# The input projection of a decoder step: one fp32 product, or three rounded products over two token halves

## What was changed

The tokens are taken in two halves (1,024 prompt tokens; then 1,024 prompt and 64 sampled tokens, in parts of 384, 384 and 320), and all 20 weight columns are loaded once for each half. ScalarE rounds every tile of x and every weight column to float32r and VectorE (x) or GpSimd (weights) subtracts, so that each product becomes three: high x high, weight high x token low, weight low x token high. Four tiles of x are turned ahead of the products, the other thirteen between products of four parts (`X_TURNS`). The convolution is done for each half, with two accumulators and 30 columns carried over; its steps in the first half are cut into two of 512 tokens. SyncE issues the loads and the stores in one order; q and k are stored whole only for the sampled tokens.

```diff
--- before.py
+++ after.py
@@ -90,7 +90,11 @@
 TAPS = 31
 PAST = TAPS - 1
 EXT = PAST + NEW
-UW = PAST + SEQ + NSEQ * EXT
+HALF = SEQ // 2
+HT = HALF // P
+WIDE = HALF + TAIL
+PADDED = HALF + P
+PARTS = (((0, 512), (512, 512)), ((0, 384), (384, 384), (768, 320)))
 
 
...
-            def products(u, c):
-                s, n = CHUNKS[c][0], used(c)
-                for k in range(KT):
-                    mm = nc.tensor.matmul(bank[c][:, 0:n], wcol[u][:, k, :], xT[:, k, s:s + n],
-                                          start=(k == 0), stop=(k == KT - 1))
-                mm.then_inc(acc_ready, 1)
...
-            def keep_x(u, tile, column):
-                act.wait_ge(xt_ready, 2 * tile + 1)
-                nc.scalar.copy(xT[:, 0:4, ds(column, P)],
-                               bank[2 * u][:].rearrange("p (k t) -> p k t", k=4)).then_inc(xt_act, 1)
...
+        x_high, x_low = sb("xT_high", [P, KT, WIDE], F32R), sb("xT_low", [P, KT, WIDE], F32R)
+        xin = [sb(f"xin{s}", [P, D]) for s in range(4)]
+        wcol, w_high, w_low = two("wcol", [P, KT, P]), two("w_high", [P, KT, P], F32R), two("w_low", [P, KT, P], F32R)
+        units = [sb(f"glu{i}", [P, PAST + HALF + NSEQ * EXT]) for i in range(H)]
+        gate, conv, feat = two("glu_gate", [P, WIDE]), two("conv_sum", [P, PADDED]), two("feat", [P, PADDED])
+        feat_high, feat_low = two("feat_high", [P, HALF]), two("feat_low", [P, HALF])
+        rows = two("rows", [P, HT + 1, P])
...
+        column = lambda c: (c - QF) * P if c >= QF else c // 2 * P + (4 * C - c % 2 * C)
+        X_TURNS = {(0, 0): {1: 4, 3: 5, 5: 6, 7: 7}, (NC - 1, 1): {0: 8, 3: 9, 7: 10},
+                   (NC, 0): {1: 11, 4: 12, 7: 13}, (NC, 1): {1: 14, 4: 15, 7: 16}}
+        X_NEEDED = {(0, 0): 4, (0, 1): 8, (NC, 0): 11, (NC, 1): 14, (NC, 2): 17}
+        SETUP, LAST_ROWS = 2, NC + KF
...
+            def load_x(t):
+                wait(sp, x_turned, 2 * (t - 4) + 2)
+                sp.dma_start(xin[t % 4][:], g.x_prompt[t * P:(t + 1) * P, :]).then_inc(x_in[t % 4], 16)
+
+            def load_w(j):
+
+                wait(sp, w_split, j - 1)
+                sp.dma_start(wcol[j % 2][:], w_v[:, :, column(j % NC):column(j % NC) + P]).then_inc(w_in[j % 2], 16)
+
+            def store_conv(half, i):
+                n = half * H + i
+                sp.wait_ge(conv_step, 2 * TAPS * (n + 1))
+                at, w = (HALF, TP - HALF) if half else (0, HALF)
+                sp.dma_start(g.convT[i][:, at:at + w], conv[n % 2][:, 0:w]).then_inc(conv_out[n % 2], 16)
...
+            def turn_x(t):
+                pe.wait_ge(x_in[t % 4], 16 * (t // 4 + 1))
+                n = P if t < QT else TAIL
+                if t == HT:
+                    pe.wait_ge(state_kept, 3)
+                for half in range(2):
+
+                    wait(pe, x_split, 2 * (t - 1) + half + 1)
+                    for k in range(4):
+                        kk = 4 * half + k
+                        mm = nc.tensor.transpose(bank[4 + half][:, k * P:k * P + n], xin[t % 4][0:n, kk * P:(kk + 1) * P],
+                                                 g.ident[0:n, 0:n])
+                    mm.then_inc(x_turned, 1)
...
+            pe.wait_ge(zeroed, H + 4)
+            for t in range(4):
+                turn_x(t)
+            before = None
+            for j in range(2 * NC):
+                u = j % 2
+                if j == SETUP:
+                    turn_setup()
+                if j == LAST_ROWS:
+                    turn_last()
+                pe.wait_ge(w_split, j + 1)
+                for p, (s, n) in enumerate(PARTS[j // NC]):
+                    b = bank[(first(j) + p) % 4][:, 0:n]
+                    if (j, p) in X_NEEDED:
+                        pe.wait_ge(x_split, 2 * X_NEEDED[j, p])
+
+                    wait(pe, kept, first(j) + p - 3)
+                    for k in range(KT):
+                        nc.tensor.matmul(b, w_high[u][:, k, :], x_high[:, k, s:s + n], start=(k == 0), stop=False)
+                        nc.tensor.matmul(b, w_high[u][:, k, :], x_low[:, k, s:s + n], start=False, stop=False)
+                        mm = nc.tensor.matmul(b, w_low[u][:, k, :], x_high[:, k, s:s + n], start=False,
+                                              stop=(k == KT - 1))
+                        if k == KT - 1:
+                            mm.then_inc(acc_ready, 1)
+                        if k in X_TURNS.get((j, p), {}):
+                            turn_x(X_TURNS[j, p][k])
+                    if before is not None and has_rows(before[0]):
+                        turn_rows(*before)
+                    before = (j, p)
+            turn_rows(*before)
...
+            def keep_x(t):
+                n, at = (P if t < QT else TAIL), t % HT * P if t < QT else HALF
+                if t >= HT:
+                    act.wait_ge(acc_ready, first(NC - 1) + 1 if t < 11 else first(NC))
+                for half in range(2):
+                    act.wait_ge(x_turned, 2 * t + half + 1)
+                    nc.scalar.copy(x_high[:, 4 * half:4 * half + 4, at:at + n],
+                                   bank[4 + half][:].rearrange("p (k t) -> p k t", k=4)[:, :, 0:n]).then_inc(x_cast, 1)
+
+            def cast_w(j):
+                act.wait_ge(w_in[j % 2], 16 * (j // 2 + 1))
+
+                wait(act, acc_ready, first(j - 1) if j >= 2 else 0)
+                nc.scalar.copy(w_high[j % 2][:], wcol[j % 2][:]).then_inc(w_cast, 1)
...
+            def feature_free(j):
+
+                c, u = j % NC, j % 2
+                if c >= QF + 2 or j >= NC:
+                    old = j - 2 if c >= QF + 2 else j - NC + VF - QF + 2
+                    if has_parts(old):
+                        act.wait_ge(low_ready, part_no(old) + 1)
+                    if has_rows(old):
+                        act.wait_ge(rows_turned, turn_no(old, len(PARTS[old // NC])))
+                else:
+                    act.wait_ge(state_turned, 3)
+                if j >= NC:
+                    wait(act, tail_out[u], 16 * ((c - QF) // 2) if c < VF else 16 * H)
+                if has_parts(j):
+                    wait(act, high_out[u], 16 * (part_no(j) // 2))
+
+            def keep_feature(j, p, b):
+                s, n = PARTS[j // NC][p]
+                u, m = j % 2, min(n, HALF - s)
+                if p == 0:
+                    feature_free(j)
+                if has_parts(j):
+                    nc.scalar.copy(feat_high[u][:, s:s + m].bitcast(F32R), b[:, 0:m])
+                nc.scalar.copy(feat[u][:, s:s + n], b[:, 0:n]).then_inc(kept, 1)
+
+            def keep_rows(j, p):
+                n, u = turn_no(j, p), j % 2
+                s, w = PARTS[j // NC][p]
+                tiles = -(-w // P)
+                if p == 0:
+                    r = j % NC - KF
+                    wait(act, rows_out[u], r // 2 * 16 if j < NC else H * 16 + r // 2 * 32)
+                act.wait_ge(rows_turned, n + 1)
+                nc.scalar.copy(rows[u][:, s // P:s // P + tiles, :],
+                               bank[6 + n % 2][:, 0:tiles * P].rearrange("p (t f) -> p t f", f=P)).then_inc(rows_kept, 1)
...
+            def split_x(t):
+                n, at = (P if t < QT else TAIL), t % HT * P if t < QT else HALF
+                for half in range(2):
+                    dve.wait_ge(x_cast, 2 * t + half + 1)
+                    nc.vector.tensor_tensor(x_low[:, 4 * half:4 * half + 4, at:at + n],
+                                            bank[4 + half][:].rearrange("p (k t) -> p k t", k=4)[:, :, 0:n],
+                                            x_high[:, 4 * half:4 * half + 4, at:at + n], ALU.subtract
+                                            ).then_inc(x_split, 1)
+
+            def convolve(half, i):
+                n = half * H + i
+                at = 2 * TAPS * n
+                acc = conv[n % 2]
+                dve.wait_ge(glu_ready, n + 1)
+
+                wait(dve, conv_out[n % 2], n // 2 * 16)
+                for j in range(TAPS):
+                    for what in range(2):
+                        if j:
+
+                            dve.wait_ge(conv_step, at + 2 * j + what - 1)
+                        if half == 0:
+                            s = what * 512
+                            src, to = units[i][:, s + j:s + j + 512], acc[:, s:s + 512]
+                        elif what == 0:
+                            src, to = units[i][:, j:j + HALF], acc[:, 0:HALF]
+                        else:
+                            src, to = sample(i, j, j + NEW), by_seq(acc[:, HALF:WIDE])
+                        if j == 0:
+                            nc.vector.tensor_scalar(to, src, taps[:, i, 0:1], bias[:, i:i + 1], ALU.mult, ALU.add
+                                                    ).then_inc(conv_step, 1)
+                        else:
+                            nc.vector.scalar_tensor_tensor(out=to, in0=src, scalar=taps[:, i, j:j + 1], in1=to,
```

(238 more changed lines are left out.)

178 lines of the change are left out of this document (30 added, 148 removed).

## What the kernel has to compute

```python
def in_projection(x, w_in):
    b, s, _ = x.shape
    p = jnp.einsum("bsd,de->bse", x, w_in)
    q = p[..., :QK_WIDTH].reshape(b, s, N_HEADS, 2 * HEAD_DIM)
    k = p[..., QK_WIDTH:2 * QK_WIDTH].reshape(b, s, N_HEADS, 2 * HEAD_DIM)
    v = p[..., 2 * QK_WIDTH:2 * QK_WIDTH + ATTN_WIDTH].reshape(b, s, N_HEADS, V_DIM)
    glu_a, glu_b = jnp.split(p[..., 2 * QK_WIDTH + ATTN_WIDTH:], 2, axis=-1)
    return q, k, v, glu_a * jax.nn.sigmoid(glu_b)
...
def conv_module(u, prev, w_dw, b_dw, ln_g, ln_b):
    ext = jnp.concatenate([prev.astype(u.dtype), u], axis=1)
    y = lax.conv_general_dilated(
        ext, w_dw[:, None, :].astype(u.dtype), window_strides=(1,), padding="VALID",
        dimension_numbers=("NWC", "WIO", "NWC"), feature_group_count=CONV_CH)
    y = jax.nn.silu(layer_norm(y + b_dw, ln_g, ln_b))
    return y, ext[:, -(CONV_WIDTH - 1):]
...
def decoder_layer(x, conv_prev, attend, lam_init, w_in, ...):
    b, s, _ = x.shape
    q, k, v, u = in_projection(x, w_in)
    lam = diff_lambda(lam_q1, lam_k1, lam_q2, lam_k2, lam_init)
    o = rms_norm(attend(q, k, v, lam), subln_g) * (1.0 - lam_init)
    c, conv_state = conv_module(u, conv_prev, w_dw, b_dw, conv_ln_g, conv_ln_b)
    mix = jnp.concatenate([o.reshape(b, s, ATTN_WIDTH), c], axis=-1) @ w_o
    x = layer_norm(DEEPNORM_ALPHA * x + mix, ln1_g, ln1_b)
    ffn = moe_ffn(x, w_router, b_router, w_gate, w_up, w_down, w_sh_gate, w_sh_up, w_sh_down)
    x = layer_norm(DEEPNORM_ALPHA * x + ffn, ln2_g, ln2_b)
    return x, k, v, conv_state
```

## The kernel as it stood

| what | us |
|---|---|
| time of the kernel, median of three runs | 4207.95 |
| profiled execution, span | 4206.8 |
| TensorE products busy, whole span | 3690.5 (88%) |
| VectorE busy, whole span | 2153.5 (51%) |
| ScalarE busy, whole span | 1617.4 (38%) |
| GpSimd busy, whole span | 1345.6 (32%) |
| products of the projection, line 198, x1600, busy | 595.5 |
| convolution steps, line 358, x240, busy | 314.6 |

### Its profile

The page is one execution under the profiler, slowest core; times in us unless marked ns, Lnnn a source line. Parts: engine busy times, 40 slices in busy tenths (PEclk is TensorE's granted clock), DMA queues, the critical chain, the costliest instruction groups (busy, mean ns, idle before and its releaser), DMA issues. The chain is left out here.

```text
span 4206.8 us, 67735 instructions
## 1 busy us (share of the span) xinstructions
PE 3690.5 (88%) x21000; PEld 2518.2 (60%) x21001; DVE 2153.5 (51%) x4082; ACT 1617.4 (38%) x3323; POOL 1345.6 (32%) x1087
## 2 busy tenths in 40 slices
PE   7999995888879988969965879999999999999991
PEld 4444443666646656647853556667676666667660
DVE  1700995777755545536873235544444443443446
ACT  1011111666644434436631134433333433333433
POOL 0112210000033333323324744444444444444444
PEclk9999997999989989989977989999999999999996
DMA  3003335333089999983315469987888977787886
GB/s 112 20 24 146 138 97 125 71 80 68 2 322 408 409 381 374 401 351 107 106 53 176 137 207 253 275 238 196 218 225 227 268 170 192 190 209 176 230 203 192
DMA packets 362907, 818.10 MB, mean 194 GB/s; under 512 B 32665, under 2 KB 212121, under 8 KB 327383
## 3 DMA queue, kind: packets, MB, share of 16 engines
q0 software_dynamic: 121760, 487.71, 38.3%
q1 hardware_dynamic: 240958, 327.91, 24.8%
HBM read 659.79 MB, written 156.10 MB: 194 GB/s over the span
## 5 line engine op out<-in xcount | busy, mean ns | idle before, releaser
L1750 POOL DMA_INDIRECT y_s<-y_rows,scatter_now x322 | 546.4, 1697 | 414.2 <-DVE scatter_now L1938 231.4
L1815 PE MATMUL y_ps<-down_w,hiddenT 128*128 (+1 forms) x1416 | 639.9, 595 | 1.3 <-DVE y_rows L1939 1.3
L1824 PE MATMUL gate_up_ps<-gu_high,x_highT 128*128 128x512 f32 x1416 | 573.7, 405 | 31.6 <-DVE x_lowT L1914 21.5
L198 PE MATMUL p_bank<-xT,wcol 128*128 128x512 f32 (+1 forms) x1600 | 595.5, 532 | 2.6 <-ACT rows L300 1.1
L1826 PE MATMUL gate_up_ps<-gu_high,x_lowT 128*128 128x512 f32 x1416 | 557.5, 394 | 0.0
L1825 PE MATMUL gate_up_ps<-gu_low,x_highT 128*128 128x512 f32 x1416 | 555.8, 392 | 0.0
L198 PEld LDWEIGHTS p_bank<-xT,wcol 128*128 128x128 f32 x1600 | 280.1, 192 | 301.0 <-issue 298.1
L1815 PEld LDWEIGHTS y_ps<-down_w,hiddenT 128*128 128x128 f32 x1416 | 256.0, 191 | 257.8 <-issue 257.5
L1742 POOL DMA_INDIRECT x_rows<-x_s,gather_now x179 | 179.7, 1004 | 583.5 <-DVE gather_now L1908 525.0
L1920 DVE TENSOR_TENSOR gu_low<-gu_raw,gu_high 128x1024 fp32r<-128x1024 f32 x260 | 301.1, 1221 | 110.7 <-ACT gu_high L1863 105.4
L1948 DVE TENSOR_TENSOR hidden<-silu_gate,gate_up_ps 128x256 f32<-128x256 f32 x177 | 74.3, 420 | 515.3 <-ACT silu_gate L1881 515.3
(11 more groups left out here) (280 smaller groups left out, 5737.0 us busy)
## 6 DMA issues: line engine op xcount, KB each, us to landing
gu_raw<-in_w_gate_dram SPq DMA_DIRECT2D x64, 1024.0 KB, 11.7
gu_raw<-in_w_up_dram SPq DMA_DIRECT2D x64, 1024.0 KB, 15.4
down_w<-in_w_down_dram SPq DMA_DIRECT2D x64, 1024.0 KB, 6.7
wcol<-in_w_in_dram SPq DMA_DIRECT2D x20, 512.0 KB, 4.0
x_s<-x SPq DMA_DIRECT2D x17, 512.0 KB, 3.0
x_own_rows<-x_s SPq DMA_DIRECT2D x17, 512.0 KB, 3.9
out_dram<-rows POOLq DMA_DIRECT2D x8, 1024.0 KB, 7.7
x_res<-in_x_prompt_dram SPq DMA_DIRECT2D x16, 512.0 KB, 4.9
```

The costliest lines, as they stand in the source:

```text
L198: mm = nc.tensor.matmul(bank[c][:, 0:n], wcol[u][:, k, :], xT[:, k, s:s + n], start=(k == 0), stop=(k == KT - 1))
L1750: pool.indirect_dma_start(out=g.y[half], out_offset=bass.IndirectOffsetOnAxis(ap=to[half][:], axis=0), in_=y[half][:], in_offset=None, com ...
L1815: mm = nc.tensor.matmul(y_ps[half][:], hT[:, k, :], down[:, w(half, k)], start=(k == 0), stop=(k == F // P - 1))
L1824: nc.tensor.matmul(out, x_high[:, k, :], both(gu_high, k), start=(k == 0), stop=False)
```

## Timing with the edit

New time over old: 0.9905, so faster.

The kernel takes 4170.01 us after the change (median of four runs, 4164.76 to 4177.77), beside 4209.13 us of the kernel before in the same series: a ratio of 0.9905, 95% interval 0.9891 to 0.9919. It is faster by 0.95%, some 39 us; forecast were 4,058 us, in a range of 4,035 to 4,095.

The account below looks back on a forecast made before the run. TensorE was taken to bound the changed stage: columns 454 us instead of 584, plus gains from order and fewer store waits, less 10 us allowed, ended products 150 us earlier. Forecast 4,058 us, range 4,035 to 4,095.

Parts of the forecast that it names:

- The sum for TensorE: Projection products on TensorE: twenty weight columns in both halves cost 454 us instead of 584, products ending near 525 us.
- subtractions on GpSimd fit within a column: Projection stage: casts on ScalarE and subtractions on GpSimd fit within a column of 11.0 or 11.7 us.
- VectorE's end: First half's convolution on VectorE: four units need about 175 us from 60 us on, ending near 235 to 260 us.
- The way to a slower kernel: Projection products, broken up by turns and waits, run at half clock, 0.46 us each: some 300 us more; slower 0.02.
- the first product: Start of the projection on TensorE: products need four tiles of x, not seventeen, and start at about 28 us.
- turns of x between their products: Projection on TensorE: thirteen turns of x move between products and cost about 12 us.
- the 10 us allowed for tile 9: Projection: VectorE must finish the first half's convolutions before splitting tiles 8 and on; 10 us allowed for this.

## Review

### Why the prediction was wrong

**The sum for TensorE was right.** The forecast was that twenty columns of rounded products take 454 us and that the stage's products, TensorE's main work in it, end near 525 us. Undisturbed columns took 10.88 us in the first half and 11.86 in the second, turns of the rows aside as in the forecast: 20 x 22.74 = 455 us. With 30 of 31 taps of the first half's convolution left out, the products ended at 527 us. That this is so close to 525 is partly luck, since smaller errors, told below, offset each other.

**The step that failed: "subtractions on GpSimd fit within a column".** The forecast took such a subtraction, by no row, for a short job beside VectorE's convolution, and put its cost to TensorE at nothing. Alone it is one, at 2.4 us. But four of them, each for a weight column that TensorE needed next, took 32 to 36 us, since VectorE's chain of 512-element steps, about 40 us of them back to back, did not let GpSimd read SBUF until it was over. TensorE waited 99.0 us in all, and each time came back at a granted clock of 0.50: the four columns behind these waits took 12.6 to 14.5 us instead of 10.9 to 11.9, some 10 us more together. That VectorE's chain shut GpSimd out is the main cause of the small gain: 99 + 10 = 109 us of the 112 us between the forecast 4,058 and the measured 4,170 us.

It is shown from four sides. With the taps cut into 960 and 64 elements instead of twice 512, waits and elements the same, TensorE waited 1.9 us for GpSimd and the kernel took 4,093.8 us, ratio to before 0.9736 (0.9715 to 0.9757). With each step waiting for the one just before, 1.5 us and 4,120.5 us. With the same chain put into the second half as well, there were eight waits of 189.1 us together and 4,256.8 us (one run). And with GpSimd filling zeros in the first half, so that the low parts of weights, q and k are left out there, fills of 0.95 us ran in the middle of a chain of 39.84 us, while a product of GpSimd that reads SBUF took 21.62 us, until that chain was over; the kernel took 4,065.7 us.

The Trainium skill, page "SBUF — State Buffer", section "Who interferes with whom", says that a VectorE instruction with two SBUF inputs contends with a GpSimd instruction that reads SBUF, and not with one that only writes it. The traces agree: 32 to 36 us for the one, 0.95 us for the other. The same section of the Trainium skill says that issue order, not the shape of an operation, decides who blocks. Here shape decided as well: a subtraction that came 6.8 us into a chain waited for all the rest of it with steps of 512 and 512 (35 us), and one that came as late took 3.26 us with steps of 960 and 64. The measurement decides.

**VectorE's end was under-sized, behind the first limit.** The forecast had the four chains end at 235 to 260 us and allowed 10 us for TensorE's wait at tile 9 of x, which VectorE lets through only once those chains are done. That holds only while GpSimd doesn't read beside the chains: with fills in place of its subtractions the chains stayed at 40 us and ended at 230 us, and VectorE kept TensorE no more than 3.2 us at any turn of x. Once GpSimd gets its turns, each is paid by VectorE, about 2 us for one: with 960 and 64 the chains took 44 to 61 us and ended at 283 us, and TensorE waited 18.5 us at tile 9; with waits on each step, 310 us and 27.5 us, and a late store of the second unit's sums, ahead of other stores in SyncE's order, cost TensorE 17.7 us more. In the change itself the chains ended at 293 us, but TensorE was later still. So curing the one limit uncovers the next, and those two kernels took 28 and 55 us more than the one with fills.

**The way to a slower kernel did not come.** The forecast's fear, products at half clock throughout, was seen for 3 to 5 us behind each long wait (the granted clock 0.50 of full speed from 103 to 107 us, products 0.43 us apart, then 0.23), in the first 6 us of products at the same distance, and in two stretches behind shorter waits (379 to 385.5 and 607.7 to 614.3 us, at 0.50). Small terms went both ways: the first product came at 24.67 us, forecast 28; the three columns with turns of x between their products took 19.2, 16.0 and 26.3 us instead of 10.9, 11.9 and 11.9, some 27 us more, forecast 12; and the 10 us allowed for tile 9 were not needed while VectorE was in time.

### What to carry to other kernels

Before work is moved to GpSimd beside a chain on VectorE, look at what both read: if VectorE's steps take two SBUF tiles and follow each other without a break, and GpSimd's step reads SBUF too, reckon with a wait until the chain's end, and not only with the step's own length, until a trace shows otherwise. Equal steps of 512 with early waits, which kept VectorE full, shut GpSimd out here; one short step in each pair let it in. And what GpSimd then gets is taken from VectorE, so ask which engine is late next, and which stores stand behind the one that waits for it.

### What the runs showed of the hardware

- A chain of 512-element steps with two SBUF inputs (39.84 us for 60, 0.66 us from one to the next) kept GpSimd's reads out until its end, and one subtraction so took up to 36 us; steps of 960 and 64, or of 1,024 and 64, did not keep it out for more than about 1.3 us. With a wait for each step, VectorE is busy 21.25 of 22 us (66 to 88 us) where the change has 22.00, and GpSimd was let in. But idle time of VectorE is not what it takes: with 960 and 64 it is busy 22.00 of the same 22 us, and GpSimd was let in too.
- Not every arrival was shut out. In the change the subtraction at 177.70 us, 1.8 us into its chain, took 2.49 us; in the kernel with both halves alike the one at 472.96 us, 1.9 us into its chain, took 2.43. Reads that followed at once on one that had got in got in as well: in the change the gate's product 4.3 us into that chain took 2.45 us, and with both halves alike two short ones, 6.7 and 7.4 us into a chain, took 0.76 and 0.77 us. Reads that came 6 us and more into a chain without such a one before them waited for its end, 32 to 36 us in the change. Why the first steps of a chain let GpSimd in, and why 960 and 64 do throughout, no run here shows.
- In the other direction the block is the same: where GpSimd has its turn, VectorE's step waits. In the change a step that takes 0.74 us otherwise took 2.88 us beside the subtraction of 177.70 us. That is how, with steps of 960 and 64, four chains of 40 us grew to 44 to 61 us.
